# Decoder trunk step on eight cores: constant products in the norms' gaps, split state products, a first k-tile in passes

## The diff under test

Four places change. TensorE multiplies the identity with a constant tile of 256 columns, in plain float32, into a bank nobody reads before it is overwritten: twice ahead of the first norm's mean, four times behind it, eight times ahead of the second norm's first turn and once behind it. The state products go in two pairs, one behind gate piece 21 and one behind piece 22; VectorE and so the splits follow this order. The first k-tile is taken in three passes over the four pieces, each with its own wait, rather than piece by piece with all three passes.

```diff
@@ block.vector @@
-            upto_gate(20)
+            upto_gate(21)
             dve.wait_ge(state_landed, 16)
             dve.wait_ge(s_out, 1)
             dve.wait_ge(s_kv, 1)
...
-            upto_gate(21)
+            upto_gate(22)
             inverse(1, slice(HA, HA + HR))
@@ block.tensor @@
-            for tiles in (*([k] for k in range(KD - 2)), [KD - 2, KD - 1]):
+            def keep_clock(bank, n):
+
+                for _ in range(n):
+                    nc.tensor.matmul(ps[:, bank, 0:2 * P], ident[:], ident_ones[:], start=True, stop=True)
+
+            pe.wait_ge(x_hi, 1)
+            pe.wait_ge(head_hi, 1)
+            for pas, (m, pick) in enumerate(((xh, 0), (xl, 0), (xh, 1))):
+                if pas:
+                    pe.wait_ge(*((x_lo, 1) if pas == 1 else (head_lo, 1)))
+                for p in range(HEAD):
+                    for half in range(2):
+                        nc.tensor.matmul(ps[:, 2 * p + half, 0:HALF], parts_of(p, P)[pick][:, 0],
+                                         m[:, 0, half * HALF:half * HALF + HALF], start=pas == 0, stop=False)
+            for tiles in (*([k] for k in range(1, KD - 2)), [KD - 2, KD - 1]):
...
             pe.wait_ge(consts, 16 * CONSTS)
+            pe.wait_ge(resid, 5)
+            keep_clock(0, 2)
             pe.wait_ge(added, KD + 1)
             for a in range(2):
                 mm = nc.tensor.matmul(ps[:, 6 + a, 0:HALF], ones[:], x_sum[:, a * HALF:a * HALF + HALF], start=True, stop=True)
             mm.then_inc(mean, 1)
-
+            keep_clock(0, 4)
...
             mm.then_inc(s_out, 1)
-            pe.wait_ge(t_lo, 2)
-            for h in range(HR):
-                mm = nc.tensor.matmul(ps[:, 4 + h // 2, RV * (h % 2):RV * (h % 2) + RV], kr_new[0:TDEC, RK * h:RK * h + RK],
-                                      vr_new[0:TDEC, RV * h:RV * h + RV], start=True, stop=True)
+            for half in range(2):
+                gate(21 + half)
+                pe.wait_ge(t_lo, 2)
+                for h in (2 * half, 2 * half + 1):
+                    mm = nc.tensor.matmul(ps[:, 4 + h // 2, RV * (h % 2):RV * (h % 2) + RV], kr_new[0:TDEC, RK * h:RK * h + RK],
+                                          vr_new[0:TDEC, RV * h:RV * h + RV], start=True, stop=True)
             mm.then_inc(s_kv, 1)
-            gate(21)
-            gate(22)
             gate(23)
...
+            keep_clock(0, 8)
             pe.wait_ge(x2_ready, 1)
             pe_turn(pe, "x2", x2_row, 0)
+            keep_clock(0, 1)
```

## The computation

```python
def ffn_sublayer(x, w_gu, w_down, g, b):
    return layer_norm(ALPHA * x + 0.5 * swiglu(x, w_gu, w_down), g, b)
...
    xs = ffn_sublayer(xs, ffn1_w_gu[l], ffn1_w_down[l], ln_g[l, 0], ln_b[l, 0])
    qa, ka, va, qr, kr, vr, gr, ga, gb = split_inputs(xs, w_in[l])
    ...
    oa = diff_post(diff_attention(qa, k_all, v_all, q_pos_s, k_pos_s, lam), da_subln_g[l], lam_init)
    s_new, o_r = retention_chunk(state_ret[l], qr, kr, vr)
    ob = ret_post(o_r, gr)
    xs = merge_sublayer(xs, oa, ob, ga, gb, w_branch_a[l], w_branch_b[l], w_out[l], ln_g[l, 1], ln_b[l, 1])
    xs = ffn_sublayer(xs, ffn2_w_gu[l], ffn2_w_down[l], ln_g[l, 2], ln_b[l, 2])
```

## The kernel as it stood

| what | value |
| --- | --- |
| time, median of 3 runs (lowest, highest) | 786.98 us (785.78, 787.32) |
| the profiled execution: its own time, its span | 787.36 us, 785.5 us |
| spans of the eight cores | 779.5 to 785.5 us |
| mean granted TensorE clock of the cores | 0.982 to 0.988 |
| busy: TensorE, VectorE, ScalarE, GpSimd | 738.2, 517.7, 402.6, 70.3 us |
| chain of waits by engine: TensorE, VectorE, DMA, ScalarE | 75%, 12%, 5%, 4% |

### Profiler output for the unedited kernel

One profiled execution on the slowest core, in us unless ns is written; L12 is line 12 of the kernel. 1 busy time (PEld: TensorE's weight loads), 2 busy tenths in 40 slices (PEclk: granted clock), 3 DMA queues, 4 the chain that ended last, 5 costly groups with the idle time before them and its releaser, 6 DMA issues.

```text
span 785.5 us, 13509 instructions; the slowest of 8 cores (779.5 to 785.5 us)
## 1 busy us (share of the span) xinstructions
PE 738.2 (94%) x5510; PEld 649.3 (83%) x5510; DVE 517.7 (66%) x722; ACT 402.6 (51%) x623; POOL 70.3 (9%) x52
## 2 busy tenths in 40 slices
PE   6999999999999999999799997999999899799995
PEld 6998999999999999999799984678899755466653
DVE  5668888888883433232875474764433969899995
ACT  5346555556652322122544444644463866688873
POOL 0000000000000000000534564020100000000000
PEclk9999999999999999999999999999999989899998
DMA  8313322233322843331533849975785999799960
GB/s 256 131 55 108 108 85 87 98 108 108 108 108 67 273 145 108 108 108 54 144 108 108 100 126 326 322 237 181 175 244 191 327 320 342 240 309 333 344 246 15
DMA packets 26958, 136.76 MB, mean 174 GB/s; under 512 B 5120, under 2 KB 6656, under 8 KB 12876
## 3 DMA queue, kind: packets, MB, share of 16 engines
q1 hardware_dynamic: 23728, 125.66, 49.5%
q0 software_dynamic: 2592, 9.18, 4.1%
q10 hardware_dynamic: 576, 1.05, 0.5%
HBM read 134.45 MB, written 1.43 MB: 173 GB/s over the span
## 4 chain that ended last, share of the span: by engine, by line
PE 75%; DVE 12%; DMA 5%; ACT 4%; issue 3%; SPq 1%; DVEq 0%; ACTq 0%
PE ps L457 30%; PE ps L1635 17%; PE ps L480 16%; PE ps L1811 4%; DVE w_lo L413 4%; DMA w_raw<-in_gr 2%; DMA w_raw<-in_down 2%; ACT w_hi L410 2%; PE ps L1831 1%; PE ps L1834 1%; DMA w_raw<-in_qr 1%; DVE prod L1221 1%; DVE prod L1208 1%; SPq L640 1%; ACT hh L765 1%
## 5 line engine op out<-in xcount | busy, mean ns | idle before, releaser
L413 DVE TENSOR_TENSOR w_lo<-w_raw,w_hi 128x1024 fp32r<-128x1024 f32 x116 | 143.2, 1248 | 117.5 <-ACT w_hi L410 117.2
L410 ACT CAST w_hi<-w_raw 128x1024 fp32r<-128x1024 f32 x116 | 120.3, 1047 | 148.2 <-PE ps L457 98.0
L386 DVE TENSOR_TENSOR a_lo<-w_raw,a_hi 128x512 fp32r<-128x512 f32 x108 | 73.3, 688 | 23.3 <-ACT a_hi L383 21.3
L1635 PE MATMUL ps<-xh,a_hi 128*128 128x258 f32 x288 | 82.2, 286 | 4.8 <-ACT u_kept L768 4.8
L413 DVE TENSOR_TENSOR w_lo<-w_late,w_hi 128x1024 fp32r<-128x1024 f32 x66 | 78.8, 1221 | 9.7 <-ACT w_hi L410 9.5
L1635 PE MATMUL ps<-xl,a_hi 128*128 128x258 f32 x288 | 80.9, 284 | 0.5 <-ACT u_kept L773 0.5
L1635 PE MATMUL ps<-xh,a_lo 128*128 128x258 f32 x288 | 81.3, 282 | 0.0
L1635 PE MATMUL ps<-t_lo_x,a_hi 128*128 128x258 f32 x288 | 81.2, 282 | 0.0
L383 ACT CAST a_hi<-w_raw 128x512 fp32r<-128x512 f32 x108 | 65.5, 618 | 30.4 <-DVE w_raw L1141 11.7
L410 ACT CAST w_hi<-w_late 128x1024 fp32r<-128x1024 f32 x66 | 68.2, 1048 | 19.6 <-PE ps L480 16.8
L457 PE MATMUL ps<-xh,w_hi 128*128 128x258 f32 x320 | 67.2, 292 | 9.8 <-DVE w_lo L1082 7.3
(11 more groups left out here) (327 smaller groups left out, 1630.2 us busy)
## 6 DMA issues: line engine op xcount, KB each, us to landing
w_raw<-in_up SPq DMA_DIRECT2D x29, 1024.0 KB, 6.0
w_raw<-in_down SPq DMA_DIRECT2D x15, 1024.0 KB, 7.1
w_late<-in_up SPq DMA_DIRECT2D x13, 1024.0 KB, 8.2
w_late<-in_down SPq DMA_DIRECT2D x8, 1024.0 KB, 11.6
xT<-in_x SPq DMA_DIRECT2D x16, 258.0 KB, 9.5
w_raw<-in_ka SPq DMA_DIRECT2D x4, 1024.0 KB, 4.9
w_raw<-in_qa SPq DMA_DIRECT2D x4, 1024.0 KB, 6.5
w_raw<-in_gr SPq DMA_DIRECT2D x4, 1024.0 KB, 13.8
```

What stands on the lines that cost most here:

```text
L386: nc.vector.tensor_tensor(low, src, high.bitcast(F32), ALU.subtract).then_inc(*((lo_split, FIRST["down1"] - 2 * HEAD) if end else (op_lo, 1)))
L410: nc.scalar.copy(high, raw).then_inc(hi_split, 1)
L413: nc.vector.tensor_tensor(low, raw, high.bitcast(F32), ALU.subtract).then_inc(lo_split, 1)
L1635: mm = nc.tensor.matmul(ps[:, bank, 0:HALF], w[:, k], m[:, k], start=start and k == 0 and pas == 0, stop=k == KD // 2 - 1 and pas == 2, sk ...
```

## Forecast, written ahead of the run

The prediction took TensorE to bound the kernel nearly everywhere (94% busy). Its terms, 0.9 + 0.4 + 4 + 1.9 = 7.2 us, gave a forecast of 779.8 us, range 776.5 to 784.5.

## On the chip

Faster: a run takes 0.85% less time than it did.

| what | value |
| --- | --- |
| time after, median of 4 runs (lowest, highest) | 780.80 us (780.06, 781.77) |
| before, beside these runs | 786.66 us |
| ratio after to before, 95% interval | 0.9915, 0.9895 to 0.9935 |
| the profiled execution: its own time, its span | 780.97 us, 779.2 us |
| busy: TensorE, VectorE, ScalarE, GpSimd | 741.0, 517.3, 403.4, 70.8 us |

The account below looks back on a forecast made before the run.

Parts of the forecast that it names:

- First k-tile in passes: At the kernel's start, high products begin once the high parts are complete and remainders arrive meanwhile; about 0.9 us kept.
- First norm: At 381 to 385 us, clock 0.58 costs TensorE about 1.7 us; GpSimd and VectorE leave about 0.4 us to gain.
- State products: Behind a gate piece: wait covered (1.1 us), products about 1.8 us, pieces behind warm (1.7 us); 4 us of 4.6 expected.
- Second norm: At 683 to 685 us, constants fit into VectorE's norm at full clock, first two pieces then run warm; about 1.9 us.
- The rival: At the second norm, eight constants' products at half speed outlast VectorE by about 3 us; about 789 us (slower: 0.05).

## Afterwards

### Why the prediction was right in its sum, and where a step missed

The main cause of the gain is the new place of the state products, behind a gate piece. Putting them back alone brought the time from 0.9915 to 0.9947 of the kernel before, and the two stretches that hang on them, from the sampled output to the end of the output projection, from 45.37 to 49.16 us (mean of eight cores). The constants are second: leaving them out alone brought the time to 0.9944, which the noise does not tell from 0.9947, but cost 1.53 us in its stretches, against 3.79.

- **Direction and sum.** The prediction said 779.8 us, 7.2 us less, from TensorE's stretches. Measured were 780.8 us, 5.9 us less by the medians, and 6.05 us at TensorE's last matmul. The state products and the second norm were sized too large, by 0.5 and 0.8 us, and that is the difference. What was gained in a stretch was still there at the end, as the prediction said, though TensorE does not bound everything behind: it still waits 1.09 us for VectorE's split of a branch piece.
- **First k-tile in passes, 0.9 us expected.** TensorE began 1.29 us after ScalarE's first cast began, where it was 2.10: 0.81 us on every core. The mechanism was the one named: high products first, remainders made meanwhile. At the first product of the third k-tile 0.65 us of it are left in the mean of the cores (9.80 to 9.15), and 0.60 to 0.86 us over the six kernels with the passes. No run took this part out alone.
- **First norm, 0.4 us expected.** 0.47 us (13.48 to 13.01). The half clock had cost up to 1 us on some cores and nothing on others, because VectorE holds the stretch at 13.0 us anyway. The prediction named it as what feeds TensorE there, beside GpSimd, whose part no run separates.
- **State products, 4 us expected.** 3.48 us with what follows (2.92 + 0.56). The term was sized on the slowest core of before, whose state stretch was 11.65 us; on that core it came to 7.69, 3.96 us less. But the eight cores of one execution had 8.45 to 11.65 us at the same instructions, since the clock fell at another point on each, and on core 1 not at all. The split between causes was off too, and that its sum came near is in part luck: the prediction gave 3.5 of 4.6 us to the clock and 1.1 to the covered wait, and the earlier splits, which it named, had no price. The old order at full clock took 47.17 us for the two stretches, on core 1 of the kernel before, and 47.2 on the four cores that kept the clock when two products of constants stood in the old wait. The mean of before was 48.85 and the changed kernel has 45.37, so the clock is worth 1.68 us and the order 1.80. Of these, 0.75 are the covered wait, less the cost of the split in pairs, and 1.05 the splits of branch pieces, for which TensorE now waits 1.09 us in place of 0.72 + 1.47. With the two products of constants in the old wait the state products ran at full clock on all cores (1.99 us), yet on four cores the clock fell right behind them.
- **Second norm, 1.9 us expected.** This is the step that missed: "the first two pieces then run warm". They did on four of eight cores; on the others the clock fell near the first up piece, on the slowest core within the first us behind its start. The mean gain was 1.07 us (95.27 to 94.20). The eight constants took 3.62 us and left 1.23 us idle ahead of the turn and 0.85 us behind it. With ten and three constants in place of eight and one the clock held on all eight cores of one execution and the stretch came to 93.45 us, 1.82 less than before: the size expected, with a gap filled more fully than the change fills it. That the fuller gap is the reason is likely and not shown: with eight and one the clock held on 21 of 32 cores over four kernels, from four to seven of eight.
- **The rival**, constants at half speed that outlast VectorE's norm, did not come: they ran at full clock, and the norm kept its 6.46 us.

The constants as a whole were worth 1.53 us by the stretches (the kernel without them had 13.73 and 95.01 us there), the state part more than twice that (3.79).

The Trainium skill, in "TensorE: Matmul & The Clock Gate", Part 1 (the HAM clock gate), says that the gate watches TensorE on a schedule of its own that a kernel does not restart, so that the point of a change differs from run to run. The traces agree, here from core to core: one and the same stretch of the kernel before took 8.45, 10.0 and 11.6 us on cores of one execution.

### What to carry to other kernels

A short wait next to narrow products can cost twice: the wait itself, and half clock in the wide products behind. Put real wide work in front of the narrow products first; that covers the wait, starts the work that hangs on it earlier, and here held the clock on every core, while 1.13 us of constants in the same wait did not (more of them were not tried there). Where a gap has no real work, constants help, and filling it nearly to its end is worth a try: it held the clock on eight of eight cores, but in one execution. Size a clock's cost over all cores, not on the slowest.

### What the runs showed of the hardware

The clock fell without a long idle time. With a wait of 1.13 to 1.18 us between products with 4 columns and products with 4 rows it fell on seven of eight cores of the kernel before and on all eight with the state products put back, and with the wait filled by 1.13 us of constants still on four. With one gate piece of wide products, some 1.5 us, in the same place, it fell on none, though the same four narrow products (1.99 us) followed in a row.

Products of the identity with constants can hold the clock. At the second norm it fell on all 16 cores of the two kernels without them. With 3.62 + 0.65 us of them it stayed at 1.00 on four to seven of eight cores, by kernel, and with 4.48 + 1.51 us on all eight. At the first norm it fell on all cores of the same two kernels and on none of those with constants there.

One fall is left that the change does not touch. In attention TensorE of core 0 waits 3.06 us for the split of a weight piece (to 489.13 us), and its clock is 0.50 from 490 to 494 us.
